# Hybrid decoder layer on 8 cores: x and first weights issued ahead, gate chain in steps, a ring of key blocks, two streams of projection units

## The chip, the cores and the metric

One Trainium2 chip, eight of its cores, each running the same program on its own data with no exchange between them. The time is that of the slowest core, in microseconds of the device. A core has TensorE (PE, its matmuls, with the loads of stationary operands shown apart as PEld), VectorE (DVE), ScalarE (ACT), GpSimd (POOL) and SyncE (SP), which here only issues transfers. Each engine takes its instructions strictly in the order in which they are written; semaphores tie the engines together. TensorE's clock has two levels, 1.2 and 2.4 GHz; the profile gives the granted clock of a stretch as a share of the higher.

## The reference

One decoder layer for 2048 tokens of width 1024, float32. After an RMSNorm a single input projection feeds two head groups of four heads each:

- gated DeltaNet (the delta side): q, k and v pass a causal convolution of four taps and SiLU, q and k are L2-normalised; `beta = sigmoid(b)`, `g = -exp(a_log) * softplus(a + dt_bias)`; then a chunked delta rule. Per chunk a triangular system is solved from the Gram matrix of the keys, and a 128 x 128 state walks from chunk to chunk. The output is normalised and gated by `silu(z)`.
- differential attention (the diff side): two causal softmax maps per head on 2 x 64 query and key columns with a distance penalty, subtracted with a learned lambda, times v; normalised and gated by its own `silu(z)`.

Both outputs are concatenated, multiplied by `w_out` and added to x; a last RMSNorm closes.

## The kernel before, in words

**Tiling.** A core owns the 256 tokens of its output and computes keys, values and the state for all tokens up to them, so each core has 2048 token rows, zeros in front. Tokens come in 16 tiles of 128 (NT), in four blocks of 512 (NG). A float32 product is made of three float16 ones, from high and low parts of x (`xTh`, `xTl`) and of each weight (`W`, part 0 and 1).

**The x phase.** Per tile i: step `xq` (load, sum of squares on ScalarE L1079, inverse root on GpSimd L1714 to L1716), `xa` (normalisation on DVE, L1406), `xb` (eight transposes on PE, L825, high part on ScalarE, low part on DVE, L1414), `ba` (the gates' own small projection, L838 to L841). The x buffer has four slots. Transfers are all issued by SP: x tile 0, the norm's row, the identity, x tile 1, six constants, then the rest.

**Weights.** Eight groups per head (keys, values, queries and z of either side), 32 in all, then eight for w_out. Each is loaded into one staging buffer `wst` (L685, L761), its high part made by ScalarE (step `w`), its low part by DVE in two halves (`w_low`, L1328), into a ring of NW = 4 slots; w_out goes over `xTh` and `xTl` once these are free (`wo`).

**Projection units.** `conv` (delta keys 0 to 3, values 4 to 7, queries 8), `dk`, `dv`, `dq` (diff side), `z`. A unit of 512 tokens is 24 matmuls of 512 columns, or 96 of 128 columns for `dv` and `z`, cut into four pieces (queries two), all at L812: 72 pieces per head. Each unit goes to one of two PSUM banks. ScalarE moves it out, DVE does four taps (L1452, L1455) and with ScalarE the SiLU (L1463).

**Gates.** After the last `ba`, DVE runs `gate_chain` (L1342 to L1394) as one step `gates`, with ScalarE and PE (L847 to L852) in between; SP writes the cumulative sums out and reads them back in broadcast (`gb`).

**The chain of a head.** `gram` per block (PE L890; DVE L1503 to L1521 scales it into A), 16 x 16 inverses on GpSimd (`sub`) with transfers around it, then per block three doubling levels (`y` L935, `z2` L955 and L957 on PE, Ys on ScalarE, TU on DVE L1540), and per chunk of 128 tokens the walk: `s1` (KS, PE L977, Rt on DVE L1554), `s2` (PE L990, vn on ScalarE), `s3` (PE L999, state S on DVE L1571). Every hop of the walk depends on the one before.

**Attention.** Per head two query tiles: scores (`sc`, PE L1016, DVE L1600), exponentials on ScalarE, combination, transposes (`pt`, L1028), product with v (`pv`, L1041). At the end `oa` and `ob` (L1072) multiply with w_out: first the three heads that are done, then the last.

**What sets the order.** `schedule()` gives every step a position on one axis, on which one projection piece is one unit; sorting by it yields the instruction order of every engine. It knows no durations. Head h's 72 pieces stand at `STARTS[h]` and on without a gap, its chain from `CHAINS[h][0]` to `CHAINS[h][1]` behind that start; the other steps lie a `LAG` behind what they need. Head 0's pieces end at 72 and head 1's start at 85.42; head 3's end at 304.5, its chain at 328.5. The chains stand at 61 to 120, 133 to 193, 203 to 267, 277 to 328.

Of the kernel before, what the change touches and what calls it, by code (L numbers as in the profile page):

```python
# [21 lines left out]
ALU = mybir.AluOpType  # L22
# [7 lines left out]
H = 4  # L30
# [31 lines left out]
GATE_PRODUCTS, GATE_ABS, GATE_ONE, GATE_G, GATE_DG = 2, 9, 10, 15, 32  # L62
# [4 lines left out]
CONV_ORDER = [j for b in range(NG) for j in (b, NG + b)] + [2 * NG]  # L67
CONVS = 2 * NG + 1
MAIN = 72
PIECES = {"conv": 4, "dk": 4, "dv": 4, "z": 4, "q": 2, "dq": 2}  # L70
# [12 lines left out]
def main_pieces(h):  # L83

    def whole(kind, i):
        n = PIECES["q" if (kind, i) == ("conv", CONVS - 1) else kind]
        return [(kind, i, p) for p in range(n)]

    keys_, values = [whole("conv", b) for b in range(NG)], [whole("conv", NG + b) for b in range(NG)]
    dk, dv = [whole("dk", b) for b in range(NG)], [whole("dv", b) for b in range(NG)]
    q, dq, z = whole("conv", CONVS - 1), whole("dq", 0), whole("z", 0)
    if h == 0:
        units = [u for b in range(NG) for u in (keys_[b], dk[b], dv[b], values[b])] + [dq, q, z]
    else:
        units = [keys_[0], values[0], dq]
        for b in range(1, NG):
            units += [keys_[b], values[b], dk[b - 1]]
        units += [dk[NG - 1], q, z] + dv  # L100
    return [piece for u in units for piece in u]

WEIGHTS = []
for _h in range(H):
    WEIGHTS += [(_h, j) for j in ((W_K, W_DK, W_DV, W_V, W_DQ, W_Q, W_GZ, W_DZ) if _h == 0 else
                                  (W_DQ, W_K, W_V, W_DK, W_Q, W_GZ, W_DZ, W_DV))]
# [7 lines left out]
LAG = {"x_load": 0.65, "x_norm": 0.82, "x_step": 2.47, "ba": 1.91, "gates": 1.67, "w_load": 0.33, "w": 2.2, "tap":  # L116
       0.61, "tap_step": 0.4, "silu": 2.5, "gb": -2.16, "gbm": 0.5, "gram": 1.33, "grama": 0.82, "gdump": 0.97,
       "gread": 4.75, "tv": 4.73, "sub": 5.09, "tput": 15.42, "tget": 21.42, "oq": 2.47, "e2": 1.44, "gq": 4.81,
       "expand": 2.46, "ofin": 3.4, "sc": 0.81, "map": 4.13, "ex": 4.46, "pr": 9.98, "prg": 11.62, "prg_step": 0.64,
       "pt": 14.2, "pt_step": 0.64, "pv": 17.8, "pvf": 19.52, "wol": -10.19, "oin": 0.46, "on": 1.11, "ota": 0.82,  # L120
       "oa": 5.98, "oa_step": 3.01, "obn": 1.15, "w_low": 0.92, "wo": -5.52, "wo_step": 2.02}
SHIFT = {"tensor": {"s2": 0.15, "pv": -0.32},
         "scalar": {"xq": 1.21, "prg": -1.27, "xb": -0.34, "e2": 0.52},
         "vector": {"convb": 0.17},
         "gpsimd": {"sub": 6.54},
         "sync": {}}


OFFSETS = {("ba", 2): 1.21, ("gates",): 0.35, ("gram", 0, 2): 0.3, ("gram", 1, 3): 0.69, ("gram", 2, 0): 0.63, ("on", 1):
           -0.81, ("otb", 0): -0.21, ("pt", 2, 1, 2): -0.37, ("s1", 2, 1): 0.12, ("s1", 2, 15): 0.34, ("s1", 3, 8): -0.8,  # L130
           ("s2", 1, 3): -1.38, ("s3", 0, 4): -0.38, ("s3", 3, 1): 0.51, ("wo", 0): -0.84, ("xb", 12): -0.28, ("xb", 4):
           -0.62, ("xb", 5): -1.67}

def schedule():

    steps = []

# [24 lines left out]
    for h in range(H):  # L162
# [4 lines left out]
        for n, (kind, i, p) in enumerate(pieces):  # L167
            add(at + n, kind, h, i, p)
            end[kind, i] = at + n
# [1698 lines left out]
```

## Time and profile before

| | |
|---|---|
| time before, median of 3 runs | 820.64 us (818.16 to 823.0) |
| the profiled execution | 822.07 us, span of its slowest core 820.3 us |
| spans of the eight cores | 808.8 to 820.3 us, clock 0.958 to 0.972 |
| busy in the span | PE 720.5 us (88%), DVE 498.4 (61%), ACT 326.5 (40%), POOL 230.1 (28%) |
| transfers | 49.05 MB, mean 60 GB/s |
| chain that ended last | PE 58%, DVE 17%, ACT 7%, DMA 6%, issue 6%, POOL 3% |

The busy share counts an engine's own instructions. A window's row gives busy time in that stretch, so its length less the PE column is what PE stood idle. "Idle before, releaser" names what came last before an instruction could start. Matmuls are pipelined: the length of a single one (379 ns for 512 columns) holds its way through the array, while in a row they follow each other at shorter distances.

### The profile page before, as it was taken

What the parts mean: (1) busy time and instruction counts of PE and PEld (TensorE: products, weight loads), DVE (VectorE), ACT (ScalarE), POOL (GpSimd) and SP (SyncE); (2) the same over time, 40 slices, a digit from 0 to 9 for tenths busy, and PEclk for the clock granted to TensorE, in tenths of its full rate; (3) what the DMA queues carried; (4) which work ended last, traced back from release to release, by engine and by line L of the source; (5) the groups of instructions that cost most, each with busy time, mean ns of one, the idle gap of its engine ahead of it and who ended that gap; (6) DMA issues with size and microseconds to landing.
All of it is one profiled execution on the core that took longest, in us unless ns stands there. A gap on an engine that the chain in (4) does not pass through costs nothing.

```text
span 820.3 us, 16228 instructions; the slowest of 8 cores (808.8 to 820.3 us)
## 1 busy us (share of the span) xinstructions
PE 720.5 (88%) x6157; PEld 520.4 (63%) x6157; DVE 498.4 (61%) x1165; ACT 326.5 (40%) x738; POOL 230.1 (28%) x472
## 2 busy tenths in 40 slices
PE   2899679896899999999899989999998889986785
PEld 1576445775657556897566558895665468974542
DVE  3678564476578467655785575548856636365715
ACT  4655341336255342363453324444623232533511
POOL 1231035452120537211214564013035451102011
PEclk9899889998999999999999999999999999998599
DMA  6553121323020022220201221200210311023201
GB/s 190 153 175 139 9 74 41 86 60 87 15 54 14 19 73 67 63 75 2 58 1 32 70 70 40 60 28 17 54 32 22 91 40 34 22 84 97 71 26 52
DMA packets 46076, 49.05 MB, mean 60 GB/s; under 512 B 28912, under 2 KB 33712, under 8 KB 45872
## 3 DMA queue, kind: packets, MB, share of 16 engines
q1 hardware_dynamic: 46000, 48.02, 20.5%
q8 instruction: 50, 0.82, 0.4%
q14 instruction: 26, 0.21, 0.1%
HBM read 40.90 MB, written 7.11 MB: 59 GB/s over the span
## 4 chain that ended last, share of the span: by engine, by line
PE 58%; DVE 17%; ACT 7%; DMA 6%; issue 6%; POOL 3%; SPq 2%; ACTq 0%; POOLq 0%; DVEq 0%
PE bank L812 28%; PE bank L955 3%; DMA wst<-in_w 3%; PE bank L957 3%; PE bank L1072 3%; PE bank L1041 3%; PE bank L1016 2%; PE bank L935 2%; DVE Cv L1455 2%; DMA SC<-in_x 2%; DVE Ck L1455 2%; DVE W L1328 2%; PE bank L890 2%; PE bank L977 2%; PE bank L990 2%
## 5 line engine op out<-in xcount | busy, mean ns | idle before, releaser
L812 PE MATMUL bank<-xTh,W 128*128 128x512 f16 (+2 forms) x896 | 280.8, 370 | 0.0
L812 PE MATMUL bank<-xTl,W 128*128 128x512 f16 (+2 forms) x448 | 166.1, 371 | 0.0
L812 PEld LDWEIGHTS bank<-xTh,W 128*128 128x128 f16 x896 | 89.3, 100 | 81.7 <-issue 8.8
L812 PE MATMUL bank<-W,xTh 128*128 128x128 f16 x1280 | 114.8, 219 | 0.1
L812 PE MATMUL bank<-W,xTl 128*128 128x128 f16 x640 | 110.8, 219 | 0.0
L812 PEld LDWEIGHTS bank<-W,xTh 128*128 128x128 f16 x1280 | 100.3, 98 | 3.5 <-issue 1.8
L1774 POOL TENSOR_TENSOR TU<-TC,block 128x512 f32<-128x512 f32 x32 | 45.5, 1448 | 104.4 <-PE bank L990 95.5
L812 PEld LDWEIGHTS bank<-xTl,W 128*128 128x128 f16 x448 | 44.5, 99 | 32.3 <-issue 2.4
L812 PEld LDWEIGHTS bank<-W,xTl 128*128 128x128 f16 x640 | 62.6, 98 | 0.0
L1540 DVE COPY_PREDICATED TU<-level,bank 128x512 f32<-128x512 uint8 x64 | 45.2, 728 | 24.4 <-PE bank L957 24.1
L955 PE MATMUL bank<-TU,Ys 128*128 128x128 f32 x256 | 52.3, 287 | 6.4 <-ACT Ys L1079 6.3
L1328 DVE SCALAR_TENSOR_TENSOR W<-wst,W 128x512 f16<-128x512 f32 x64 | 46.1, 733 | 17.0 <-ACT W L1079 17.0
L1079 ACT ACTIVATE vn<-bank 128x128 f32<-128x128 f32 x64 | 17.7, 277 | 84.9 <-PE bank L990 84.9
L957 PE MATMUL bank<-Ys,TU 128*128 128x128 f32 x256 | 51.2, 283 | 0.0
L1600 DVE CUSTOM_DVE_ANT_0 SC<-bank,keys 128x512 f32<-128x512 f32 (+2 forms) x64 | 39.0, 638 | 16.7 <-PE bank L1016 16.6
L1079 ACT ACTIVATE Ys<-bank 128x512 f32<-128x512 f32 (+1 forms) x48 | 25.0, 521 | 56.1 <-PE bank L935 40.1
L955 PEld LDWEIGHTS bank<-TU,Ys 128*128 128x128 f32 x256 | 40.8, 199 | 10.0 <-ACT Ys L1079 8.0
L1736 POOL TENSOR_TENSOR nr<-nr,nhalf 128x4 f32<-128x4 f32 x16 | 17.5, 1096 | 105.3 <-DVE nr L1507 104.7
L1328 DVE SCALAR_TENSOR_TENSOR kkv<-bank,kkv 128x512 f16<-128x512 f32 x32 | 22.1, 689 | 38.4 <-ACT kkv L1079 38.4
L1455 DVE SCALAR_TENSOR_TENSOR Cv<-raw,cw,Cv 128x512 f32<-128x512 f32 x48 | 44.4, 926 | 1.0
L1758 POOL TENSOR_TENSOR T<-T,prod 64x15 f32<-64x15 f32 (+7 forms) x120 | 40.7, 339 | 9.4
L1755 POOL TENSOR_TENSOR prod<-A,T 64x15 f32<-64x15 f32 (+7 forms) x120 | 40.0, 333 | 9.4
(211 smaller groups left out, 1373.9 us busy)
## 6 DMA issues: line engine op xcount, KB each, us to landing
wst<-in_w SPq DMA_DIRECT2D x32, 512.0 KB, 3.8
SC<-in_x SPq DMA_DIRECT2D x16, 512.0 KB, 7.1
A<-g_scr SPq DMA_DIRECT2D x16, 256.0 KB, 4.4
a_scr<-A SPq DMA_DIRECT2D x16, 256.0 KB, 2.0
wst<-in_w_out SPq DMA_DIRECT2D x8, 512.0 KB, 3.4
keys<-in_c_keys SPq DMA_DIRECT2D x1, 1024.0 KB, 10.4
A<-a_scr SPq DMA_DIRECT2D x64, 8.0 KB
TC<-t_scr SPq DMA_DIRECT2D x16, 64.0 KB, 4.1
```

What stands on the lines that cost most here:

```text
L812: mm = pe.matmul(dst, lhs, rhs, start=start, stop=stop)
L955: pe.matmul(ZB[half][:, c * P:(c + 1) * P], Ys[:, 2 * half + c, :], T_[:, 2 * half + c, :], start=True, stop=True)
L957: mm = pe.matmul(ZB[half][:, (2 + c) * P:(3 + c) * P], T_[:, 2 * half + c, :], Ys[:, 2 * half + c, :], start=True, stop=True)
L1041: mm = pe.matmul(dst[:, 0:P], pt[:, k * P:(k + 1) * P], V2[:, k, v, :], start=k == 0 and m == 0, stop=k == n - 1 and m == 2)
L1079: return nc.scalar.activation(out_, in_, func, **kw)
L1328: return dve.scalar_tensor_tensor(out=dst, in0=src, scalar=scale, in1=hi, op0=ALU.mult, op1=ALU.subtract)
L1455: op = dve.scalar_tensor_tensor(out=dst, in0=src, scalar=tap_w, in1=dst, op0=ALU.mult, op1=ALU.add)
L1540: op = dve.copy_predicated(TU[:, g % 2, :, cs, :], level[:, v, :, :][:, :, None, :].to_broadcast([P, 2, 2, P]), ZB[half][:].rearrange("p ( ...
L1600: dve.tensor_tensor_reduce(SC[:, m, cols], src[:, 0:front * P], keys[:, cols], 1.0, -3e38, ALU.add, ALU.max, sm[:, at + b:at + b + 1]).the ...
L1755: pool.tensor_tensor(prod16[on, below, known], A16[on, below, k:k + 1].to_broadcast(shape), T16[on, k:k + 1, known].to_broadcast(shape), A ...
L1758: pool.tensor_tensor(T16[on, below, known], T16[on, below, known], prod16[on, below, known], ALU.add)\
L1774: op = pool.tensor_tensor(TU[:, g % 2, side, :, :].rearrange("p c (b j) -> p c b j", b=NB), rows, mask, ALU.mult)
```

## The change

- **Start.** SP issues x tiles 0 to 3 and weights 0 to 2 before any constant, weight 1 into the value buffer `Cv`, weight 2 into `TU`; weight 3 waits for weight 0 alone. The norm's row, the identity, the gates' weights and the conv taps go out on ScalarE's queue, and one Square on a single column stands before the loop. x tiles stand 1.46 positions apart instead of 2.47, from -3.
- **128-token first units.** The first `conv` unit is computed tile by tile, 96 matmuls of 128 columns instead of 24 of 512; its piece p and piece p of the first `dv` unit wait for x tile p only and alternate in the order.
- **Gate chain.** `gates` becomes `gate_in`, `gate_exp`, `gate_g`, `gate_sum`, `gate_out`, one position apart, and `lam_in`, `lam` behind them; the lambda sums and the copy of `level` leave the way to the sum. `ones`, `tri`, `gcs`, `gct` now lie in `osb`.
- **Ring of keys.** `Ck` grows from four to six blocks; block i of head h lies in slot (4h + i) mod 6, so a block waits for the walk of the block six before it and not of the same block of the head before. The norms' small tile exists twice, by parity of the head.
- **z in two units**, one per side, of two pieces each.
- **Two streams.** From head 1 on, the units are taken from two lists, delta side and diff side, each spread between two positions; the next unit is the one that may start first, given weights, ring, chain and attention. Pieces follow each other over head borders. The last piece now stands at about 288. The chains stand at 59 to 119, 123 to 189, 193 to 259, 259 to 323. The order of weights follows from that of the units. The w_out loads start behind the unit `dv` 1 of head 3, at about 272 to 290 (before: 294 to 313).

```diff
-GATE_PRODUCTS, GATE_ABS, GATE_ONE, GATE_G, GATE_DG = 2, 9, 10, 15, 32
+GATE_PRODUCTS, GATE_ABS, GATE_ONE, GATE_G, GATE_DG, LAMBDA_SUMS = 2, 7, 8, 13, 20, 22
...
-MAIN = 72
-PIECES = {"conv": 4, "dk": 4, "dv": 4, "z": 4, "q": 2, "dq": 2}
+CB = 6
+PIECES = {"conv": 4, "dk": 4, "dv": 4, "z": 2, "q": 2, "dq": 2}
...
+FIRST_UNITS = "K0 v0 k0 V0 K1 v1 k1 V1 K2 v2 k2 V2 K3 v3 k3 V3 dq q gz dz"
+DELTA_UNITS = ("K0 V0 K1 V1 K2 V2 K3 V3 q gz",
...
+DIFF_UNITS = (None,
+              "dz dq k0 k1 k2 k3 v0 v1 v2 v3",
+              "dz dq k0 k1 k2 k3 v0 v1 v2 v3",
+              "dq dz k0 k1 v0 v1 k2 k3 v2 v3")
+DELTA = (None, (67.96, 111.1), (133.24, 178.36), (209.73, 252.74))
+UNIT_OFFSETS = {("dv", 1, 2): -1.79, ("conv", 2, 8): 2.06, ("dk", 1, 0): -0.66, ("dv", 2, 2): 0.48, ("conv", 2, 3): -1.36,
+                ("conv", 1, 6): 0.09, ("conv", 2, 6): -3.88, ("conv", 2, 4): -5.47}
+DIFF = (None, (78.56, 139.5), (149.47, 214.69), (230.34, 283.86))
+CHAINS = ((58.81, 119.33), (122.52, 189.25), (192.66, 259.06), (259.4, 323.18))
+SCORES = (3.32, 2.65, 0.8, 1.87)
+FIRST_WEIGHTS = (-2.5, -0.6, 3.5, 8.92)
...
+BY_TILES = [("conv", 0, 0), ("dv", 0, 0)]
+
+
+def piece_at(at, unit, p):
+    return at + (2 * p if unit in BY_TILES else p)
...
+    def earliest(unit):
+        kind, h, i = unit
+        n, want = pieces_in(unit), 0
+        if kind == "conv" and i < NG:
+            of, block_of = divmod(NG * h + i - CB, NG)
+            want = WALK_END[of, block_of] - n + 1 if of >= 0 else 0
+        elif kind == "conv" and i < 2 * NG:
+            want = tv_bound(h, i - NG - 2) - n + 1.5 if i >= NG + 2 else 0
+        elif kind == "conv":
+            want = CHAINS[h - 1][1] - n + 1
+        elif kind == "z" and i == 0:
+            want = CHAINS[h - 1][1] + LAG["ofin"] - n + 1.5
+        elif kind == "z":
+            want = attention_at(h - 1, end)[1][0] + LAG["pvf"] - n + 1.5
+        elif kind == "dv":
+            want = attention_at(h - 1, end)[1][1] - n + 2
+        else:
+            want = attention_at(h - 1, end)[1][0] + LAG["sc"] * (NG - 1) - n + 2
+        w = weight_of(unit)
+        if w not in weights:
+            by = staged_by(len(weights))
+            if by is None:
+                return None
+            want = max(want, by + 0.3)
+        return want
...
+    while streams[0] or streams[1]:
+        ready = []
+        for stream in streams:
+            if stream:
+                want, unit = stream[0]
+                can = earliest(unit)
+                if can is not None:
+                    ready.append((max(want, can, at), want, unit, stream))
+        at, _, unit, stream = min(ready)
+        stream.pop(0)
+        at = place(unit, at)
+    return placed, weights
...
-STARTS = (0, 85.42, 157.52, 232.49)
-CHAINS = ((60.95, 119.86), (47.4, 107.84), (45.78, 109.14), (44.25, 96))
-SCORES = (68.48, 55.56, 55.81, 55.08)
...
-    turn = [2 * i - 8 if i < 4 else LAG["x_step"] * (i - 4) + 0.3 for i in range(NT)]
+    turn = [2 * i + LAG["x_first"] if i < 4 else LAG["x_step"] * (i - 4) + 8.3 + LAG["x_first"] for i in range(NT)]
     for i in range(NT):
-        add(i - 24 if i < 3 else turn[i - 3] + LAG["x_load"], "xq", i)
+        add(i - 24 if i < 2 else turn[max(i - 3, 0)] + LAG["x_load"] + (i == 3), "xq", i)
...
+    x_read = ends_of[H - 1]["dv", 1]
+    wol_at = max(x_read + LAG["wol"], staged_at + 0.1)
+    for k in range(KT):
+        add(wol_at + LAG["wo_step"] * k, "wol", k)
+        add(wol_at + LAG["wo_step"] * k + LAG["wo"], "wo", k)
...
-        Ck = sb("Ck", [P, L])
+        Ck = sb("Ck", [P, CB * BLK])
...
+        tri, ones, gcs, gct = osb[:, 0, 0, :], osb[:, 0, 1, :], osb[0:H * NT, 1, 0, :], osb[:, 1, 1, 0:H * NT]
+        wst1 = Cv[:, :, :].rearrange("p u n -> p (u n)")
+        wst2 = TU[:, 1, :, :, :].rearrange("p s c n -> p (s c n)")
...
+        def ck(h, i, n=1):
+
+            at = (GC * ((NG * h + i // GC) % CB) + i % GC) * P
+            return Ck[:, at:at + n * P]
...
+            sp.dma_start(xs[:, 1, :], x_d[P:2 * P, :]).then_inc(x_in[1], 16)
+            sp.dma_start(wst[:], first_weight(0)).then_inc(w_land, 16)
+            sp.dma_start(xs[:, 2, :], x_d[2 * P:3 * P, :]).then_inc(x_in[2], 16)
+            sp.dma_start(wst1, first_weight(1)).then_inc(w_first[0], 16)
+            sp.dma_start(xs[:, 3, :], x_d[3 * P:4 * P, :]).then_inc(x_in[3], 16)
+            sp.dma_start(wst2, first_weight(2)).then_inc(w_first[1], 16)
...
+                    if w < NW - 1:
+                        continue
+
+                    wait(sp, w_lo, 2 * w if w >= NW else 2)
+                    sp.dma_start(wst[:], first_weight(w)).then_inc(w_land, 16)
...
+            def by_tiles(key, w):
+
+                dst, slot = pj_bank(key)[0], w % NW
+                return [(dst[:, i * P:(i + 1) * P], W[:, slot, part, k, :], xx[:, k, i * P:(i + 1) * P],
+                         k == 0 and m == 0, k == KT - 1 and m == 2)
+                        for i in range(GC) for k in range(KT) for m, (part, xx) in enumerate(((0, xTh), (0, xTl), (1, xTh)))]
...
+                        if h == 0 and j == 0:
+
+                            pe.wait_ge(x_lo, 2 * (p + 1))
+                            project(key, p, PIECES["conv"], w, by_tiles(key, w))
+                            continue
...
+            for dst, src in ((nwrow, norm_w.to_broadcast([P, D])), (ident[:], c_ident), (wba, wba_d), (cw[:], conv_d)):
+                act.dma_start(dst, src).then_inc(pre_in, 16)
             act.wait_ge(ones_set, 1)
+            a_(warm[:], nhalf[:], ACT.Square).then_inc(warmed, 1)
...
-                        if j < NG and h:
-                            dve.wait_ge(ks_mm, (NT - 1) * (h - 1) + GC * j + 3)
-                            dve.wait_ge(ds_mm, (NT - 1) * (h - 1) + min(GC * (j + 1), NT - 1))
+                        if j < NG and NG * h + j >= CB:
+                            of, block_of = divmod(NG * h + j - CB, NG)
+                            dve.wait_ge(ks_mm, (NT - 1) * of + GC * block_of + 3)
+                            dve.wait_ge(ds_mm, (NT - 1) * of + min(GC * (block_of + 1), NT - 1))
...
+                elif kind == "gate_in":
+                    gate_in()
+                elif kind == "gate_exp":
+                    gate_exp()
+                elif kind == "gate_g":
+                    gate_g()
+                elif kind == "gate_sum":
+                    gate_sum()
+                elif kind == "gate_out":
+                    dve.wait_ge(g_act, 5)
+                elif kind == "lam_in":
+                    lambda_sums()
+                elif kind == "lam":
+                    lambda_chain()
```

## Rows read from the trace of the kernel before

**Rows 1.** The core list: span and mean granted clock of the slowest core

```profile
core 5: 820.3 us, clock 0.958
```

**Rows 2.** Windows: length, busy time of PE, PEld, DVE, ACT, POOL, clock, DMA

```profile
0.00:30.27 30.27, 10.45 (x104) 8.84 (x105) 14.69 (x22) 16.37 (x28) 4.88 (x16) 0.97 0.64 183
30.27:88.80 58.53, 56.87 (x609) 38.70 (x607) 42.78 (x59) 28.99 (x56) 12.70 (x20) 0.96 0.42 136
88.80:120.00 31.20, 20.04 (x91) 10.94 (x89) 20.17 (x75) 12.58 (x37) 7.61 (x8) 0.78 0.23 54
180.00:220.00 40.00, 28.83 (x251) 23.06 (x248) 24.50 (x58) 19.11 (x42) 8.91 (x15) 0.91 0.21 53
220.00:640.00 420.00, 401.22 (x3346) 286.18 (x3343) 267.68 (x664) 170.79 (x409) 129.64 (x270) 1.00 0.16 42
640.00:670.00 30.00, 24.48 (x128) 14.81 (x126) 18.78 (x35) 7.61 (x15) 18.43 (x40) 0.89 0.26 73
730.00:780.00 50.00, 35.69 (x224) 28.39 (x225) 31.12 (x74) 21.13 (x40) 4.92 (x8) 0.73 0.28 90
```

**Rows 3.** The chain of waits: start, length, a run of projection matmuls

```profile
71.20 2.59 PE bank L812 x12
679.40 1.34 PE bank L812 x24
```

**Rows 4.** The timeline of the start: start, length, operation, idle time before

```profile
9.57 1.29 DVE L1406 SCALAR_TENSOR_TENSOR vb<-SC,xsm,kd 128x1024 f32<-128x1024 f32 x1 [8.53 <-DMA ident<-in_c_ident]
17.33 1.29 DVE L1328 SCALAR_TENSOR_TENSOR W<-wst,W 128x512 f16<-128x512 f32 x2 [0.16 <-ACT W L1079]
30.27 0.59 PE L812 MATMUL bank<-xTh,W 128*128 128x512 f16 x1
```

**Rows 5.** Groups of instructions, 0 to 88.8: busy us, mean ns, idle before

```profile
L1414 DVE TENSOR_TENSOR xTl<-bank,xTh 128x512 f16<-128x512 f32 x32 | 20.6, 684 | 12.2 <-ACT xTh L1079 12.2
L1406 DVE SCALAR_TENSOR_TENSOR vb<-SC,xsm,kd 128x1024 f32<-128x1024 f32 x16 | 20.5, 1279 | 14.1 <-DMA ident<-in_c_ident 8.5 <-POOL xsm L1716 5.6
L1455 DVE SCALAR_TENSOR_TENSOR Ck<-raw,cw,Ck 128x512 f32<-128x512 f32 x6 | 4.5, 750 | 0.2
...
L825 PE MATMUL bank<-ident,vb 128*128 128x128 f32 x128 | 20.3, 311 | 12.9 <-DVE vb L1406 12.8
L839 PE MATMUL bank<-A,xTh 128*128 128x16 f16 x127 | 8.9, 171 | 8.6 <-DVE xTl L1414 4.3 <-DVE A L1419 4.3
```

**Rows 6.** PE's waits from 88 to 115: total us, times, longest

```profile
PE bank L847 <- DVE sc L1372: 5.6, 1, 5.6
PE bank L890 <- DVE A L1521: 5.2, 1, 5.2
```

**Rows 7.** Windows: the stretch behind the gates' transpose

```profile
96.20:100.00 3.80, 3.80 (x10) 1.33 (x10) 1.86 (x10) 2.16 (x6) 0.00 (x0) 0.50 0.06 13
```

**Rows 8.** Projections at 176 to 215 (durations, first, last), then the timeline

```profile
L812 PE MATMUL bank<-W,xTh x48: 219/219/230, 176.9 to 185.1; 128*128 128x128 f16 x48
L812 PE MATMUL bank<-xTh,W x4: 379/379/379, 211.6 to 212.7; 128*128 128x512 f16 x4
...
197.73 1.06 ACT L1079 ACTIVATE W<-wst 128x1024 f16<-128x1024 f32 x1 [2.31 <-DMA wst<-in_w]
200.64 0.80 PE L999 MATMUL bank<-vn,kd 128*128 128x128 f32 x2 [4.85 <-ACT vn L1079]
```

**Rows 9.** The tile wst (durations, first, last), then the timeline

```profile
L1328 DVE SCALAR_TENSOR_TENSOR W<-wst,W x64: 673/685/1750, 17.3 to 682.5; 128x512 f16<-128x512 f32 x64
L1079 ACT ACTIVATE W<-wst x32: 1039/1048/1077, 16.2 to 677.8; 128x1024 f16<-128x1024 f32 x32
L1079 ACT ACTIVATE xTh<-wst x8: 1041/1057/1082, 713.1 to 758.0; 128x1024 f16<-128x1024 f32 x8
...
DMA to landing us min/median/max: 3.1/3.5/7.8
...
760.64 0.80 PE L977 MATMUL bank<-S,Ck 128*128 128x128 f32 x2 [3.56 <-DVE S L1571]
```

More of the change, by code:

```diff
@@ L80, in key_groups @@
     return [(b, min(4, n - b)) for b in range(0, n, 4)]
[L83 to L101, printed above, removed]
@@ new lines, in chain_of @@
+def chain_of(h):
+    chain = []
+    walk = [[("walk", g, c, s) for c in range(GC) for s in range(3)] for g in range(NG)]
+    for g in range(NG + 1):
+        levels = [s for v in range(LEVELS) for s in (("y", g, v), ("z2", g, v))] if g < NG else []
+        behind = walk[g - 1] if g else []
+        for n in range(max(len(levels), (len(behind) + 1) // 2)):
+            if n < len(levels):
+                chain.append(levels[n])
+            chain += behind[2 * n:2 * n + 2]
+    first, last = CHAINS[h]
+    return [(first + n * (last - first) / len(chain) + 0.45, step) for n, step in enumerate(chain)]
@@ new lines, with weight_of, score_base, attention_at @@
+PLANS = [chain_of(h) for h in range(H)]
+Y_END = {(h, step[1]): pos for h in range(H) for pos, step in PLANS[h] if step[0] == "y"}
+WALK_END = {(h, step[1]): pos for h in range(H) for pos, step in PLANS[h] if step[0] == "walk"}
+def weight_of(unit):
+    kind, h, i = unit
+    return h, {"dk": W_DK, "dv": W_DV, "dq": W_DQ, "z": (W_GZ, W_DZ)[i % 2]}.get(kind, (W_K, W_V, W_Q)[i // NG])
+def score_base(h, end):
+    return max(end["dk", h, NG - 1], end["dq", h, 0]) + SCORES[h]
+def attention_at(h, end):
+    first = score_base(h, end)
+    pv_at = max(first + LAG["pv"], end["dv", h, NG - 1] + 1.3)
+    return (first, pv_at), (pv_at + 0.2, pv_at + 0.2 + LAG["pv"])
@@ L134, in schedule @@
+MAIN_UNITS, WEIGHTS = main_units()
+CONV_ORDER = [[i for _, (kind, head, i) in MAIN_UNITS if kind == "conv" and head == h] for h in range(H)]
+assert all(order[-1] == CONVS - 1 for order in CONV_ORDER)
+assert MAIN_UNITS[-1][1] == ("dv", H - 1, NG - 1)
+WEIGHT_AT = {key: n for n, key in enumerate(WEIGHTS)}
 def schedule():
@@ L219, in schedule @@
                 add(base + LAG["pt"] + LAG["pt_step"] * b, "pt", h, t, b)
-            add(base + LAG["pv"], "pv", h, t)
-            add(base + LAG["pvf"], "pvf", h, t)
-            pvf_at[t] = base + LAG["pvf"]
-    for h in range(H):
-        chain = []
-        walk = [[("walk", g, c, s) for c in range(GC) for s in range(3)] for g in range(NG)]
-        for g in range(NG + 1):
-            levels = [s for v in range(LEVELS) for s in (("y", g, v), ("z2", g, v))] if g < NG else []
-            behind = walk[g - 1] if g else []
-            for n in range(max(len(levels), (len(behind) + 1) // 2)):
-                if n < len(levels):
-                    chain.append(levels[n])
-                chain += behind[2 * n:2 * n + 2]
-        first, last = CHAINS[h]
+            add(pv_at, "pv", h, t)
@@ L235, in schedule @@
+    for u in range(OT):
+        add(oin_at + LAG["on"] + u, "on", u)
+        for side in range(2):
+            add(oin_at + LAG["on"] + u + LAG["ota"] + 0.3 * side, "ota", u, side)
+        for half in range(2):
+            add(oa_at + LAG["oa_step"] * (2 * u + half), "oa", u, half)
+    ob_at = 0
+    for h in range(H):
         pos = 0
-        for n, step in enumerate(chain):
-            pos = max(pos + 0.02, STARTS[h] + first + n * (last - first) / len(chain) + 0.45)
+        for at, step in PLANS[h]:
+            pos = max(pos + 0.25, at)
@@ L571, in turn_freed @@
                 return score, score_count(*key[1:])
-            if key[0] == "gates":
-                return g_act, 5
+            if key[0] == "gate_sum":
+                return g_act, 4
             if key[0] in ("ota", "otb"):
```

411 lines of the change are left out of this document (238 added, 173 removed), and 3 rows, old and new, of the table DELTA_UNITS.

## The prediction

> **What bounds the kernel now.** I read the core list first. The slowest core, 5, has a span of 820.3 us at a mean granted clock of 0.958; the execution took 822.07 us, so 1.8 us lie outside the span [rows 1]. This one is 1.4 us above the median of the runs shown (820.64), and the sum below is made against it and moved by that at the end. All cores do the same instructions, so I work on core 5.
>
> Then the windows by stage. PE is busy 720.5 of 820.3 us. PE time not busy is the window's length less the PE column [rows 2]: 19.8 us before the first projection matmul, 1.7 in the rest of the x phase, 11.2 around the gate chain, 11.2 between 180 and 220, 18.8 in the 420 us after that (4.5%), 5.5 at 640 to 670, 14.3 at 730 to 780; the stretches without a row hold the other 17.3 of the total of 99.8. The clock column shows what else is lost: a clock of 0.78 over 31.2 us and 0.73 over 50 us. A half-speed matmul loses half its time, so the deficit times the length bounds the loss: 6.9 us at the gates, 3.6 at 180 to 220, 3.3 at 640 to 670, 13.5 at 730 to 780. So the kernel is PE work issued in a fixed order, with five holes in it. An edit is worth what it takes out of a hole; elsewhere the matmuls stay the same in number and the time is PE's.
>
> The unit I count in is a piece of a projection: 12 matmuls of 512 columns take 2.59 us (216 ns each), so 6 take 1.29; 24 of 128 columns take 1.34 (56 ns each) [rows 3].
>
> **Part 1, the start: x, weights and 128-token units.** Before: the first projection matmul issues at 30.27, because conv block 0 waits until four x tiles are split [rows 4]. After, piece p of the first two units waits for x tile p alone, four x tiles and three weights are issued ahead of the constants, and the norm row goes out on ScalarE's queue. The first normalisation ran at 9.57 after a wait that ended with the ident transfer, and the first weight split on DVE ran at 17.33 [rows 4]. Of these, x0 and w0 now stand ahead of seven constants, and I put the normalisation at 8.5, the weight split at 13 and the first piece at 15. That is 15 us earlier, but the head start is not kept: the x tiles must follow. Per tile DVE spends 1.28 us on the normalisation and 2 x 0.68 on the split [rows 5], 2.65 in all, 42 for 16 tiles; before tile 15 in the order also stand about five weights at 2 x 0.69 [rows 9] = 7, and the taps and SiLU of two blocks and the low halves of two more, ten instructions of up to 0.75 each and two of 0.69, some 9 (an estimate from the tap row [rows 5]). From 8.5 that is 66 us. PE's transposes and gate matmuls took 20.3 + 8.9 = 29 us for 16 tiles [rows 5], 3 of them before its first piece; 22 pieces take 29: 15 + 26 + 29 = 70. So the x phase ends near 68, not at 88.6, where it ended. But at 88.6 the old order had 30 pieces behind it, and the new one has 22 at 68; eight more are 10.6 us: level at 79. Gain 10 us. Bounds: 15 if DVE hides fully; 3 if transfers that now share the queues come as late as before and every tile waits for one. I take 10, nearer the DVE rows. The edit by itself adds no PE work: 96 matmuls of 128 columns at 56 ns are 5.4 us against 24 x 216 = 5.2.
> The Trainium skill (TensorE: Matmul & The Clock Gate, Back-to-back issue gap) speaks against such units: in a real stream of load-and-matmul pairs it has about 81 ns per 128-column matmul. By it the unit would take 7.8 us, 2.5 us more than by the row; the row's 56 ns, with a weight load before each, disagrees, and the measurement decides.
>
> **Part 2, the gate chain.** PE, done with the last gate matmul at 88.8, stood 5.6 us before the cumulative sum and 5.2 before the second gram [rows 6], and between them ran 3.8 us at half clock [rows 7], 1.9 lost. The steps still take DVE and ScalarE about 5.0 us from the last gate matmul to the summed gate (5.6 less two lambda sums, which move behind). Now two pieces (2.6 us) stand between: 2.4 of the stall is left, 3.2 saved. The second gram still waits for the first one's whole DVE sequence with one piece between, since the grams are one position apart: I leave its 5.2. With the clock: gain 4. Bounds: 10.8 + 4 if both go; a loss of 3 if the DVE steps queue behind taps in the longer list (a tap is 0.75).
>
> **Part 3, the hole after head 0.** The first piece of head 1 issues at 211.6, the last of head 0 at 185.1 [rows 8]; PE is idle 11.2 us of 180 to 220 and loses up to 3.6 to the clock. The longest wait there, 4.85 us, is for vn on ScalarE, which stood behind a weight's conversion that waited for its transfer. The old plan left 13.4 positions without a piece. In the new one head 1's keys and values follow at once: the ring of six key blocks lets K0 and K1 of head 1 be written with no wait on head 0's walk, K2 and K3 wait for its first two groups only. 13 pieces are 17 us of cover against 11.2 of idle. The weights in their four slots still have to arrive. Gain 10; bounds 0 (the cover comes but the same ScalarE wait moves with it) and 14.8.
>
> **Part 4, heads 2 and 3.** The hole at 640 to 670 (5.5 idle, up to 3.3 clock) has the same make: a plan gap of 3 positions where grams wait for SiLU. Gain 4, bounds 0 and 8.8.
>
> **Part 5, the tail.** Before, eight loads of w_out were converted from 713 to 758, and in the last ones ScalarE waits for the transfer (landing 3.5 us), with Ys and vn queued behind it: PE waits 3.6 us for S [rows 9]. After, their positions end about where the last projection piece stands, so all eight run under projections. The chain of head 3 gets 64 positions in place of 52, but it has 35 positions behind the last piece where it had 24, and more of the attention falls there. PE work left after the last piece grows by about 11 positions of chain and 10 of attention, which is work, not idle; what counts is whether the chain stalls without cover. I take half of the 14.3 idle plus 9.5 (13.5 x the 0.71 busy share) clock loss, less 3 for the longer uncovered part: gain 9. Bounds: 18, and a loss of 10 (11 positions more at the 0.9 us per position that 730 to 780 lost: 23.8 over 24).
>
> **Part 6, the middle.** In 220 to 640 there is little to win (4.5% idle), and the chains now follow each other almost without a pause, so nearly all pieces and attention stand beside a chain step. I book a loss of 4; bounds a gain of 6 and a loss of 17 (4.5% becoming 8%). Splitting z into two units of two pieces adds no matmul, and an extra 256-column tanh of some 0.4 us per head on a ScalarE that is 40% busy: nothing. The second copy of the norms (nr2) costs nothing.
>
> **Sum.** -10 - 4 - 10 - 4 - 9 + 4 = -33: 822.1 - 33 = 789.1, and 1.4 below that for the median: **788 us**, 4% faster.
>
> **The rivals.**
> *A, only the start is kept.* The heads' chains, one hop after the other through PE, ScalarE and DVE, take the time they take whatever stands beside them, and start earlier by parts 1 and 2 only: -14, others zero: 807. For it: the last holes are chain waits (vn, S, Rt). Against: from 220 to 640 PE is 95.5% busy, so there PE, not the chain, sets the pace.
> *B, the holes close almost fully.* The clock never drops outside the start, the tail is covered: 822.1 - 15 - 10 - 14 - 8 - 17 + 0 = 758, less 1.4: 757. For it: every bound is a measured idle time. Against: each needs perfect order.
> *C, slower: weights come too late.* One staging buffer carries every weight from the fourth on: 0.33 issue, 3.5 landing, 1.05 ScalarE, 2 x 0.69 DVE = 6.3 us [rows 9], in a strict ring of four slots, while keys and values of a head hold two slots for some 30 pieces. A slot freed late holds back the weight of the other stream; PE and ScalarE wait in order, vn behind them. The plan allows 4.4 positions, 5.8 us of bare pieces, against 6.3: 0.5 us short if nothing stands between, up to 3 if a slot is late. With 24 such weights at 2 us: 48 - 33 = +15, 837. It decides from 33/24 = 1.4 us per weight. Against: on average there is one weight per 25 us (32 in the span); it needs bunching.
> *D, the change does less than it says:* transfers started together land together, so the first tile is no earlier, and the projections of head 1 wait on ring and banks: start -3, hole 0, rest as forecast: -3 - 4 - 4 - 9 + 4 = -16: 805.
> The Trainium skill (DMA: Bandwidth & Descriptors, Queues, rings and completion order) has every transfer engine alternate between the queues that have work, packet by packet. By it the norm row on ScalarE's queue passes the seven big ones on SyncE's, which speaks against D; no row of before has both queues loaded.
>
> **Chances.** Forecast (770 to 801) 0.50; A and D together 0.24; B 0.14; C 0.08; 0.04 for other ways near no change. Range 760 to 820: it leaves out half of B's lower end, and C. Faster by over 0.5% (which is about what a measurement here can tell from none, 4 us) 0.86; within 0.04 above and below, 0.05; slower 0.09. The forecast's own range is 770 to 801.
>
> **What would show it.** Part 1: first piece on PE near 15 (right between 12 and 19), last x split near 68; x phase with DVE over 85% busy. Part 2: a PE wait of 2 to 3 us before the sum, about 5 before the second gram. Part 3: idle under 3 us in the 40 us around the end of head 0's pieces, pieces of head 1 at once behind. Part 5: no w_out conversion after the last piece, and the clock full for most of the tail. C would show as PE waits on the low half of a weight, or ScalarE idle on weight transfers far above now. If the first piece is early and the chain's first step is not, part 1 is wrong; if PE's idle share in the middle passes 7%, part 6 is.

## The result and the profile after

The changed kernel takes 809.22 us, the median of 4 runs (807.67 to 810.45), beside 820.85 (818.16 to 823.0) for the kernel before on the same chip: a ratio of 0.9859, 95% interval 0.9824 to 0.9893. It is 1.4% faster where 4% was forecast. The time lies in the range, 21 us above the forecast. In some executions cores of one die run at a lower granted clock and the time is some per cent longer, and the times and ratios below are of the others; of experiment 5 that leaves one of four, and the ratios of 6 to 8 are somewhat low, as two executions of the kernel before beside them (831 and 832 us, two cores at 0.93) still count.

Profile after, the page, then the core list. Its slowest core is 4; the execution took 807.67 us, 2.2 of them outside the span. The main projection matmuls stand on L974, the x transposes on L987, the gate sum on L1009, the gram on L1059, the solve's first product on L1104, the chain's steps on L1146 to L1168.

```profile
span 805.5 us, 16393 instructions; the slowest of 8 cores (799.0 to 805.5 us)
## 1 busy us (share of the span) xinstructions
PE 713.1 (89%) x6229; PEld 521.6 (65%) x6229; DVE 495.8 (62%) x1169; ACT 327.6 (41%) x743; POOL 235.5 (29%) x472
...
PE   1997879899898999999999999999997899878686
PEclk9999889989999999999999999999998999998998
...
core 4: 805.5 us, clock 0.968
```

The windows below cut both kernels at the same work: at the first L1104 (before: L935) of each head. Columns as in [rows 2]. First the kernel before:

```profile
0.00:153.90 153.90, 120.13 (x1094) 80.33 (x1095) 93.87 (x203) 66.55 (x140) 43.81 (x85) 0.93 0.38 111
153.90:316.10 162.20, 144.88 (x1055) 100.67 (x1054) 109.21 (x260) 67.28 (x159) 55.25 (x109) 0.98 0.18 50
316.10:483.10 167.00, 160.43 (x1409) 116.64 (x1409) 105.69 (x259) 68.37 (x160) 53.75 (x109) 1.00 0.17 45
483.10:653.60 170.50, 160.22 (x1404) 117.38 (x1404) 104.11 (x258) 68.17 (x160) 49.74 (x108) 0.99 0.16 43
653.60:820.30 166.70, 134.80 (x1201) 105.42 (x1199) 85.48 (x188) 56.18 (x120) 27.55 (x65) 0.89 0.17 54
```

The changed one:

```profile
0.00:153.00 153.00, 118.53 (x1154) 83.22 (x1154) 95.04 (x203) 66.26 (x140) 45.25 (x84) 0.94 0.36 107
153.00:316.60 163.60, 150.16 (x1119) 105.15 (x1120) 111.03 (x268) 72.44 (x169) 58.92 (x114) 0.98 0.20 57
316.60:478.80 162.20, 156.99 (x1403) 116.71 (x1402) 102.06 (x256) 68.09 (x160) 49.45 (x106) 1.00 0.17 47
478.80:644.60 165.80, 155.31 (x1385) 116.25 (x1385) 103.48 (x255) 65.55 (x159) 52.65 (x106) 0.98 0.15 42
644.60:805.50 160.90, 132.09 (x1173) 100.26 (x1171) 84.21 (x187) 55.23 (x118) 29.23 (x65) 0.93 0.17 55
```

The left edges are the reading: head 0 starts its solve at 153.0 (before 153.9), head 1 at 316.6 (316.1), head 2 at 478.8 (483.1), head 3 at 644.6 (653.6), and the end is 14.8 earlier. Length less the PE column, summed, is 92.4 us idle against 99.8; the other 7.4 us are busy time, and the clock is 0.93 in place of 0.89 over the last stage.

These are two single cores, each the slowest of its own execution. In the changed kernel the first solve starts between 144.5 and 153.0 us on the eight cores (before 151.8 to 154.7), and core 4 is the last of them. So the same edges, as medians of all eight cores of the two executions, with the projection pieces done by then:

| starts of the solves | head 0 | head 1 | head 2 | head 3 | end of span |
|---|---|---|---|---|---|
| before, us | 152.9 | 314.2 | 480.9 | 649.6 | 812.3 |
| changed, us | 147.4 | 310.6 | 473.0 | 638.8 | 801.0 |
| pieces done, before | 62 | 120 | 191 | 261 | 288 |
| pieces done, changed | 60 | 122 | 192 | 259 | 288 |

Three experiments below (4, 5 and 6) keep the order up to the first solve as in the change; their medians there are 148.6, 147.8 and 147.2, so this figure repeats within 1.4 us. By it the first solve starts 5.5 us earlier, with two pieces fewer behind it (2.6 us of PE work at 1.29 each), and head 1's is 3.6 earlier with two more. Parts 1 to 3 of the forecast had put 24 us there; about 3 show at head 0 and 6 at head 1, as an estimate from these two rows. The last stage is no shorter at the median: 163.2 us against 162.5. Core 5 of the kernel before, from which the forecast was made, had the longest last stage of its execution, 166.7 (the others 161.1 to 163.8).

**The start.** DVE's timeline at its first normalisation, and DMA issues of the first 20 us (operation, count, size, median us to landing), both after:

```profile
14.72 2.48 DVE L1601 SCALAR_TENSOR_TENSOR vb<-SC,xsm,kd 128x1024 f32<-128x1024 f32 x2 [13.67 <-DMA cw<-in_conv]
...
kd<-in_norm_w ACTq DMA_DIRECT2D x1, 512.0 KB, 7.8
ident<-in_c_ident ACTq DMA_DIRECT2D x1, 64.0 KB, 9.5
A<-in_wba ACTq DMA_DIRECT2D x1, 32.0 KB, 11.1
cw<-in_conv ACTq DMA_DIRECT2D x1, 24.0 KB, 12.6
```

The first normalisation runs at 14.72, 5.2 us later than before [rows 4]: one semaphore counts the norm row, ident, the gate weights and the taps, and DVE waits for all four, though it needs the norm row alone. The taps, 24 KB, land 12.6 us after issue, at 14.7. The window between their issue and their landing (DMA share and GB/s are the last two columns):

```profile
2.10:14.70 12.60, 0.00 (x0) 0.00 (x0) 0.00 (x0) 3.78 (x6) 1.49 (x4) 1.00 0.89 264
```

The transfer engines are 89% busy there. The first x tile is later too: its load is issued at 0.73 us in both kernels, and ScalarE's wait for it ends at 5.14 before and at 7.64 after:

```profile
5.14 1.28 ACT L1079 ACT_TABLE_LOAD   x1 [5.14 <-DMA SC<-in_x]
7.64 1.06 ACT L1248 ACTIVATE Ys<-SC 128x1024 bf16<-128x1024 f32 x1 [2.83 <-DMA SC<-in_x]
```

The second place is x tile 13, on ScalarE and then on DVE:

```profile
64.99 1.06 ACT L1248 ACTIVATE Ys<-SC 128x1024 bf16<-128x1024 f32 x1 [5.08 <-DMA SC<-in_x]
...
67.38 1.29 DVE L1609 TENSOR_TENSOR xTl<-bank,xTh 128x512 f16<-128x512 f32 x2 [5.45 <-ACT xTh L1248]
```

SyncE issues the eleven late constants from 50.1 to 54.9 us and this tile's load only behind them, at 55.35; PE's transposes have a gap from 63.3 to 71.1. The constants stand at the same place in the kernel before, so this load goes out when it did; first before, then after:

```profile
55.80 4.74 SPq L671 DMA_DIRECT2D SC<-in_x  x3
55.35 1.32 SPq L821 DMA_DIRECT2D SC<-in_x  x2
```

PE's waits up to 153 (engine, line waited for, total, times, longest):

```profile
PE bank L987 <- DVE vb L1601: 16.7, 2, 16.2
PE bank L1001 <- DVE xTl L1609: 6.0, 4, 3.1
PE bank L1059 <- DVE A L1730: 4.4, 1, 4.4
PE bank L1009 <- DVE sc L1555: 3.2, 1, 3.2
```

**The hole after head 0**, and 220 to 310 behind it; first before, then after:

```profile
220.00:310.00 90.00, 86.05 (x556) 55.07 (x553) 62.11 (x165) 38.34 (x97) 26.41 (x56) 1.00 0.14 38
```

```profile
150.00:180.00 30.00, 26.25 (x175) 19.31 (x174) 14.86 (x28) 8.60 (x17) 16.72 (x38) 0.89 0.22 63
180.00:220.00 40.00, 37.76 (x314) 26.82 (x312) 32.65 (x83) 22.07 (x49) 10.90 (x12) 1.00 0.30 84
220.00:310.00 90.00, 82.25 (x614) 56.59 (x612) 64.81 (x165) 39.73 (x96) 30.05 (x58) 1.00 0.16 45
```

180 to 220 has 2.2 us idle at full clock, where it had 11.2 at 0.91 [rows 2]. But 150 to 180 now has a clock of 0.89 (before 1.00), and 220 to 310 has 7.8 idle where it had 4.0. Over the whole stage from head 0's solve to head 1's the idle time falls from 17.3 to 13.4 us (medians of the cores 16.3 and 13.3).

### The profile page after: what moved, and what is told of

Same layout as the page of the kernel before. It is cut to its first block and busy times, and to the rows that moved or that the text cites. A ratio compares the mean times of both kernels' runs of the same rounds, so it can differ in the third digit from the quotient of the medians.

```text
span 805.5 us, 16393 instructions; the slowest of 8 cores (799.0 to 805.5 us)
## 1 busy us (share of the span) xinstructions
PE 713.1 (89%) x6229; PEld 521.6 (65%) x6229; DVE 495.8 (62%) x1169; ACT 327.6 (41%) x743; POOL 235.5 (29%) x472
## 5 line engine op out<-in xcount | busy, mean ns | idle before, releaser
L974 PE MATMUL bank<-xTh,W 128*128 128x512 f16 (+3 forms) x944 | 287.1, 363 | 3.7 <-DVE W L1512 3.3
L974 PE MATMUL bank<-xTl,W 128*128 128x512 f16 (+3 forms) x472 | 170.3, 363 | 0.0
L974 PEld LDWEIGHTS bank<-xTh,W 128*128 128x128 f16 x944 | 93.7, 101 | 83.6 <-issue 11.8
L974 PE MATMUL bank<-W,xTh 128*128 128x128 f16 x1280 | 115.6, 220 | 0.6 <-DVE kkv L1512 0.6
L974 PE MATMUL bank<-W,xTl 128*128 128x128 f16 x640 | 111.3, 219 | 0.0
L974 PEld LDWEIGHTS bank<-W,xTh 128*128 128x128 f16 x1280 | 100.8, 98 | 5.5 <-issue 3.7
L974 PEld LDWEIGHTS bank<-xTl,W 128*128 128x128 f16 x472 | 47.3, 100 | 29.5 <-issue 2.4
L974 PEld LDWEIGHTS bank<-W,xTl 128*128 128x128 f16 x640 | 62.8, 98 | 0.0
L1512 DVE SCALAR_TENSOR_TENSOR W<-wst,W 128x512 f16<-128x512 f32 x60 | 44.1, 740 | 17.8 <-ACT W L1248 17.8
L1124 PE MATMUL bank<-TU,Ys 128*128 128x128 f32 x256 | 50.6, 280 | 3.3 <-ACT Ys L1248 3.3
L1967 POOL TENSOR_TENSOR T<-T,prod 64x15 f32<-64x15 f32 (+7 forms) x120 | 43.1, 359 | 9.4
L1248 ACT ACTIVATE raw<-bank 128x512 f32<-128x512 f32 (+1 forms) x36 | 20.7, 574 | 60.7 <-PE bank L974 60.3
L1945 POOL TENSOR_TENSOR nr<-nr,nhalf 128x4 f32<-128x4 f32 x16 | 17.3, 1083 | 80.4 <-DVE nr L1716 80.4
```

Of the source, the lines that this page charges most:

```text
L974: mm = pe.matmul(dst, lhs, rhs, start=start, stop=stop)
L1124: pe.matmul(ZB[half][:, c * P:(c + 1) * P], Ys[:, 2 * half + c, :], T_[:, 2 * half + c, :], start=True, stop=True)
L1248: return nc.scalar.activation(out_, in_, func, **kw)
L1512: return dve.scalar_tensor_tensor(out=dst, in0=src, scalar=scale, in1=hi, op0=ALU.mult, op1=ALU.subtract)
L1945: pool.tensor_tensor(nr2[:, h % 2, RT, at], nr2[:, h % 2, SSE, at], nhalf[:].to_broadcast([P, GC]), ALU.pow)\
L1967: pool.tensor_tensor(T16[on, below, known], T16[on, below, known], prod16[on, below, known], ALU.add)\
```

## The experiments

Each is an edit of the changed kernel. The kernel before took 821.7 us beside the first four and 822.4 beside the others (medians). Ratios are against it; the change itself stands at 0.9859. "At the median core" means the median of the eight cores of the profiled execution.

**1. The norm waits for less.**

```
-            for dst, src in ((nwrow, ...), (ident[:], c_ident), (wba, wba_d), (cw[:], conv_d)):
-                act.dma_start(dst, src).then_inc(pre_in, 16)
+            for dst, src, done in ((nwrow, ..., pre_in), (ident[:], c_ident, pre_in),
+                                   (wba, wba_d, wba_in), (cw[:], conv_d, cw_in)):
+                act.dma_start(dst, src).then_inc(done, 16)
```

Users of the gate weights and of the taps wait for their own semaphore.

> The changed kernel, but the first normalisation waits for the norm row and the identity alone; the gates' weights and the conv taps, which follow them on ScalarE's queue, have waits of their own, on ScalarE and before the first tap. Theory S (the start was lost to that wait: DVE's first normalisation ran at 14.7 us, its last input landed then, 5.2 us later than before): the first normalisation at about 10, the first projection piece 4 to 5 us earlier than 23.8, and the time about 806, 3 us or more below the changed kernel's 809.2, because the chains start that much earlier. Rival X (the x phase is paced later on, by DVE and the late constants, so an early start is waited away at the tiles 13 to 15): first piece earlier as well, but the first y stays at 153 and the time within 1 us of 809.2.

804.76 us, ratio 0.9819 (0.9787 to 0.9851). DVE's timeline:

```profile
10.65 1.29 DVE L1602 SCALAR_TENSOR_TENSOR vb<-SC,xsm,kd 128x1024 f32<-128x1024 f32 x1 [9.60 <-DMA ident<-in_c_ident]
```

The first normalisation is 4.1 us earlier, and the time 4.5 less by the medians; the two intervals overlap, so by itself this run settles only the mechanism. At the median core the first solve is 2.1 us earlier than in the change (145.3 against 147.4) and the end 2.3: about half of the earlier start is lost again before the first solve.

**2. The late constants go behind the last x tile.**

```
-                    if i == NT - 4:
+                    if i == NT - 1:
```

> The changed kernel, but the eleven late constants are issued behind the last x tile and not behind tile 12. Theory X: ScalarE's 5.1 us wait for x tile 13 (ended at 65.0) goes, the last transposes of x come at about 76 instead of 81, and the time falls by 3 to 4 us, to 805 to 806. Theory S alone: the x phase is late from its first tile, and the time stays within 1 us of 809.2. If both hold each gives a part, 1 to 3 us.

803.33 us, ratio 0.9802 (0.9763 to 0.984). PE's wait for the split x tiles, up to 100 us:

```profile
PE bank L1001 <- DVE xTl L1609: 1.7, 3, 1.1
```

1.7 in place of 6.0. The 4.3 us that went are near the 4.7 by which the first solve is earlier at the median core (142.7); the last transposes of x come at 73.8, not 81.0. The time is 5.9 less by the medians; its interval, too, overlaps that of the change.

**3. Both.**

> Both edits: first normalisation not behind the taps' transfer, late constants behind the last x tile. If the start was lost at these two places, the two gains add: 6 to 9 us below 809.2, so 800 to 803, with the first y at 145 to 147 in place of 153. If DVE paces the x phase (16 tiles of 2.65 us and the splits of weights), the sum is less than either theory says, 2 to 4 us, and the first y near 150.

798.48 us, ratio 0.974 (0.9702 to 0.9779), below the change's interval and the fastest kernel run here. Its windows, cut as above:

```profile
0.00:142.10 142.10, 115.80 (x1153) 82.16 (x1154) 93.37 (x203) 66.28 (x140) 46.16 (x84) 0.95 0.39 115
142.10:302.30 160.20, 147.30 (x1119) 103.35 (x1120) 109.89 (x268) 72.34 (x169) 59.04 (x114) 1.00 0.23 58
...
631.00:794.80 163.80, 135.47 (x1174) 103.09 (x1172) 84.56 (x187) 55.57 (x118) 29.07 (x65) 0.90 0.17 54
```

Head 0 starts its solve 10.9 us earlier than in the change, and the span ends 10.7 earlier: what is won at the start is kept. At the median core the two are 9.2 and 11.6. Both are more than was expected (6 to 9 us, first y at 145 to 147), and the two gains add.

**4. w_out late.** The eight loads are put back to position 294 and on, where they stood before the change. But the last projection piece has moved from 303 to 288 since: in the kernel before five of the eight conversions ran behind the last projection matmul, in the change one, in this kernel all eight. So it does more than take the change back.

```
-    wol_at = max(x_read + LAG["wol"], staged_at + 0.1)
+    wol_at = max(x_read + LAG["wol"], staged_at + 0.1, 294.3)
```

> The changed kernel, but the eight w_out loads stand where the old plan had them, from position 294 on (the last after the last projection piece) and not from 272. If the tail's gain of 6 us (from the first y of head 3 to the end, 166.7 before, 160.9 after) comes from that, as forecast, this loses 6 to 9 us: 815 to 818, with ScalarE waits on transfers of w_out after the last piece. If the tail's gain has another cause (the chain of head 3 on 64 positions in place of 52), it stays within 2 us of 809.2.

819.42 us, ratio 0.9981 (0.9956 to 1.0006): 10.2 us more than the change, a little above what was expected; nearly all of the change's gain is gone. The last stretch of this kernel, then of the change:

```profile
700.00:815.70 115.70, 81.92 (x569) 59.86 (x566) 60.91 (x142) 41.13 (x80) 8.99 (x22) 0.79 0.17 62
```

```profile
700.00:805.50 105.50, 78.99 (x618) 57.00 (x616) 58.81 (x144) 37.29 (x77) 8.98 (x22) 0.90 0.15 51
```

Idle 33.8 against 26.5 us, at a clock of 0.79 against 0.90: ScalarE's conversions stand between the steps of the last chain, PE waits, and its clock falls. At the median core the stage from head 3's solve to the end takes 173.9 us, in the change 163.2, in the kernel before 162.5.

**5. The gap put back.** One line, so that head 1's first piece stands where it stood before:

```
+    at = 85.42
     while streams[0] or streams[1]:
```

> The changed kernel, but no projection piece of head 1 stands before position 85.4 (the old plan's gap of 13.4 positions behind head 0's pieces is back; all later pieces stand up to 12 positions later, the chains as in the changed kernel). If the filled gap is what the two streams give (forecast: 10 us), the time is 817 to 821. If the pieces that now stand there were only taken from later stretches, where PE then idles instead (PE idle in the stretch of head 0's chain fell by 3.9 us only), the time is 809 to 813.

910.69 us: a miss of all that was expected. Cores 0 to 5 span 884 to 891 us, where those of the change span 799 to 806, so the line costs some 88 us (medians of cores 0 to 3: 888.4 against 800.5). PE's waits over the span, on the slowest core:

```profile
PE bank L1105 <- POOL TU L1984: 21.7, 4, 6.6
...
PE bank L1060 <- DVE Ck L1671: 11.8, 5, 9.6
```

In the change PE waits 0.2 us for TU on GpSimd and 1.7 for Ck over the whole span. The line moves the grams of heads 1 to 3 some 12 positions back (the first by 13), while the chains' positions are fixed numbers. In the written order the first half of a head's inverted blocks is read back at 122, 194 and 266, and its solve starts at 123, 194 and 266; in the change it is read at 108, 182 and 254 and used at 123, 193 and 260. So this kernel doesn't undo the gap alone: it takes away the lead of the block inversion on GpSimd before the solve. The two waits explain a part of the loss: they are 31.6 us longer than in the change, while PE's whole idle time is 147.6 us at the median core against 90.3, and its busy time 739.6 against 711.4. That the rest follows from them is argued, not shown. What the gap alone was worth this run doesn't say.

**6. A ring of four.**

```
-CB = 6
+CB = 4
```

> The changed kernel with a ring of four key blocks: a block waits for the same block of the head before, and the order of the units follows (three gaps of 5, 8 and 7 positions behind head 0's pieces, all later pieces up to 15 positions later, the last at 304). If the ring is what lets the streams fill the chains, this loses what the gap loses and more: 820 to 828. If the ring does little, 809 to 813.

905.47 us, ratio 1.0974, far above what was expected. PE's waits:

```profile
PE bank L1059 <- DVE Ck L1670: 22.0, 5, 11.2
PE bank L1104 <- POOL TU L1983: 19.3, 6, 6.2
```

The same two waits, and the same reason in the order: with four blocks the keys wait for the walk of the head before, the read-back falls at 119, 197 and 269, and the solve starts at 123, 197 and 269. The six blocks are worth about 96 us to this plan. That is not a gain over the kernel before, whose four blocks went with chains placed later (the first read-back of head 1 at 124, its solve at 133).

**7. Block units in place of 128-token units**, with the x tiles five positions earlier.

```
-BY_TILES = [("conv", 0, 0), ("dv", 0, 0)]
+BY_TILES = []
-       "x_first": -3.0
+       "x_first": -8.0
```

> The changed kernel with its first two units waiting for four x tiles again and the x steps 5 positions ahead, as in the old plan (the first unit as 24 matmuls of 512 columns). If the 128-token units give what the earlier first piece suggests (23.8 against 30.3 us), this loses 3 to 6 us: 812 to 815. If they only move work within an x phase paced by the tiles (30 pieces are done at 100.1 us against 96.3 in the kernel before), it is the same or faster: 805 to 810.

812.77 us, ratio 0.9841 (0.9752 to 0.9929), by the medians 0.9883: not to be told from the change. At the median core the first solve is 3.1 us later than in the change (150.5 against 147.4), head 1's 0.8 earlier, and the end the same (800.8 against 801.0). The edit moves the x steps as well, so it doesn't price the 128-token units alone. (The 96.3 in the expectation is where the 31st piece of the kernel before begins; its 30th ends at 88.6.)

**8. The gate steps at one place.**

```
-       "gate_step": 1.0
+       "gate_step": 0.01
```

> The changed kernel, but the gate steps stand 0.01 positions apart, so that no projection piece lies between them. PE waited 3.2 us there in the changed kernel against 5.6 before: the forecast's part 2 says 3 to 4 us slower, 812 to 813. Rival: the x phase and the gates are one chain to the first gram, and what PE does meanwhile is paid back there: within 1.5 us of 809.2.

811.34 us, ratio 0.9838 (0.975 to 0.9927), by the medians 0.9866: also not to be told from the change. PE's waits from 60 to 130:

```profile
PE bank L1009 <- DVE sc L1555: 5.9, 1, 5.9
PE bank L1059 <- DVE A L1730: 3.8, 1, 3.8
```

The wait before the sum is 5.9 in place of 3.2, so the stepping takes 2.7 us off that wait, and 0.6 comes back at the second gram. At the median core the first solve is 5.0 us later than in the change (152.4 against 147.4) and the end 3.4 later (804.4).

## Why the prediction was wrong, step by step

**Part 1, the start (10 us forecast): the step that failed most.** Parts 1 and 2 together, forecast at 14, brought 0.9 us at head 0's solve on the slowest cores and 5.5 at the median core, with two pieces fewer done; experiment 8 loses 5.0 of the 5.5 without part 2's step, which leaves 0.5 for part 1. The first piece issued at 23.8, not 15 (before 30.3 [rows 4]); 30 pieces were done at 100.5, not 79 (before 88.6); the last x split ended at 83.6, not 68 (before 87.7). The forecast read when x0 and the first weight would land, and not what the waiting instruction counts: DVE waited for four transfers of which it needed one, on a second queue that shared the same loaded engines. And it priced the x phase by DVE's work (2.65 us a tile), while the loads of tiles 13 to 15 stand behind eleven other issues in SyncE's order and the first of them went out at 55.35, when it did before. Undoing both waits (experiment 3) brings 10.7 us, the size that was forecast for this part, though not by the forecast's dates: even then the first piece issues at 20.7. Its premise "the x tiles must follow" was right; that DVE sets their pace was not.
The first place is rival D's first half, transfers started together landing together: engines 89% busy, the first x tile 2.5 us later than before, and the 24 KB of taps landing 12.6 us after issue. The forecast had weighed a rule against D, that of the Trainium skill (DMA: Bandwidth & Descriptors, Queues, rings and completion order) by which each engine alternates between queues packet by packet. The trace doesn't refute it, but it gave no early landing: the norm row on the other queue took 7.8 us, where it had taken 6.8 on the shared one before. That the load on the engines decided, and not the queue, is the likely reading; no run changed one without the other.

**Part 2, the gates (4 forecast).** The wait before the sum fell from 5.6 to 3.2 [rows 6]; 2.4 was forecast. The second gram's 5.2 was to stay; it is 4.4. The waits alone give 3.2 us. Experiment 8 takes 2.1 of them away, in waits, and moves the first solve by 5.0 at the median core and the end by 3.4, though its time can't be told from the change. The step held in kind and size.

**Part 3, the hole after head 0 (10 forecast).** The local claim held: idle 2.2 in place of 11.2, and the clock at 1.00. What failed is that all of it counts as time won. Head 1's solve starts at 316.6 against 316.1. PE did more in that stage (150.2 busy against 144.9): 62 pieces in place of 58, 5.2 us of work drawn ahead from later stages. But part of the idle came back: 3.8 more in 220 to 310, and the clock at 0.89 in 150 to 180, where PE now waits 2.6 us at once for Ys. Over the stage 3.9 us of idle went (3.0 at the median core), where 10 were forecast; at the median core the stage is 2.3 us longer with 5.2 more work in it, which says the same. How much of the filled gap is in the 4.8 and 4.7 us by which the stages up to the solves of heads 2 and 3 are shorter was not separated: experiment 5 changed the lead of the grams with it, and the clean version, gap and later chains moved together, was not run.

**Part 4, heads 2 and 3 (4 forecast).** The stage from head 2's solve to head 3's is 4.7 shorter (165.8 against 170.5), but not by its idle time, which is 10.5 against 10.3: 67 projection pieces stand in it in place of 70, 3.9 us of work that is done in other stages. The number fits by luck and its reason does not hold: the hole at 640 to 670 went, and another stands at 615 to 630 (before 1.3 us idle), where one wait for vn takes 5.0 us:

```profile
615.00:630.00 15.00, 10.02 (x47) 5.97 (x46) 5.96 (x18) 5.01 (x14) 4.90 (x10) 0.77 0.15 44
```

**Part 5, the tail (9 forecast).** It held in kind, not in size. On the slowest cores the last stage is 5.8 shorter; at the median core it is 0.7 longer, with idle time down from 31.2 to 28.4, busy time up by 3.1 and the clock the same (0.91). The forecast read core 5's clock of 0.73 at 730 to 780 as the kernel's, while the other seven had 0.76 to 0.83 there; and it took 3 us for the longer part without pieces beside it. Experiment 4 shows that the early loads are needed for this plan (10.2 us), not that they shorten the old tail: with the old positions of the loads the new tail takes 173.9 us, the old one 162.5. The conversions of w_out on ScalarE, after, and PE's waits from 640 on:

```profile
L1248 ACT ACTIVATE xTh<-wst x8: 1042/1054/1057, 677.2 to 719.3; 128x1024 f16<-128x1024 f32 x8
...
PE bank L1159 <- DVE Rt L1763: 5.6, 3, 4.1
PE bank L1168 <- ACT vn L1248: 5.1, 6, 1.8
PE bank L1146 <- DVE S L1780: 2.4, 5, 0.6
```

The last conversion starts at 719.3 (before 758.0 [rows 9]), 4 us behind the last projection matmul. The wait for S, 3.56 us at once before [rows 9], is now 0.6 at most. The clock of the last stage is 0.93 on this core, not full, and Rt has the longest single wait, 4.1.

**Part 6, the middle (a loss of 4 forecast).** After, the same window reads

```profile
220.00:640.00 420.00, 396.55 (x3408) 290.23 (x3406) 269.15 (x675) 174.00 (x414) 133.53 (x275) 0.99 0.16 43
```

23.5 us idle where it had 18.8 [rows 2]: 5.6% in place of 4.5%, 4.7 us more. The size held.

So the sum failed by its first term, by most of the third, and at the median core by the fifth. That the other four add up to -13, near the 14.8 by which the span is shorter (11.3 at the median core), is in part luck. Rival A (807) gave nearly the right time for the wrong reason: its kept start of 14 us is the part that did not come. Rival D (805) named the start rightly; the hole did close locally. C, late weights, left little mark: over the whole span PE waits 3.3 us for a weight, and ScalarE 20.3 us for their transfers (before 17.0).

## What to carry to other kernels

A semaphore that counts several transfers makes each user wait for the slowest; where transfers are pulled ahead, first ask for each waiting instruction which of the counted ones it needs, and what stands ahead of the next loads on their issuing engine. Two such edits were worth 10.7 us here, about what the forecast had put on the whole start. The idle time that leaves a hole is a gain only so far as the idle time of the whole stage falls: 9.0 us left the hole, 3.9 the stage. Compare the starts of the next chain together with the work done by then. A plan of fixed positions is a unit: moving one stream 12 positions with the chains left in place cost some 88 us. And a gain of this size read from one core of each kernel can be that core's own: the slowest cores show 0.9 us at the first solve and 5.8 in the tail, the medians of eight show 5.5 and -0.7.

## What the runs showed of the hardware

A small transfer can take long under load: 24 KB took 12.6 us from issue, while the engines were 89% busy at 264 GB/s, though only three transfers stood ahead of it on its queue. And a part of the gain is busy time: of 14.8 us on the slowest cores, 7.4 are idle time gone and 7.4 busy time gone with no fewer matmuls, at a mean clock of 0.968 in place of 0.958; at the median core 6.6 are idle and 4.4 busy time. Cores that run the same instructions in one execution start the first solve up to 8.5 us apart.

What stays open: what the filled gap is worth by itself; what the early w_out loads are worth against the old tail; whether grams placed later would cover the 4.4 us wait at the second one; and whether the first normalisation, which in experiment 3 runs at 11.6 behind ident, gains if it waits for the norm row alone. None of these was run.
